# Last layer of a mixture-of-experts trunk: the last expert's rows kept on chip, other rows turned by identity products

## The chip, the cores and the metric

One core of a Trainium2 chip runs the whole kernel. The metric is device time in microseconds (us) of an execution; the median of several runs is given. The engines are TensorE (PE), VectorE (DVE), ScalarE (ACT), GpSimd (POOL) and SyncE (SP), which only issues transfers here; transfers run on 16 DMA engines.

## The reference

The reference is one inference step of a trunk with two layers that share their weights, on 384 tokens of 1024 features (128 context tokens, 256 latent ones), all in float32. A layer has three parallel attention groups and an output projection, and then a mixture of 16 experts, top 2 for each token:

```
weights, experts = router(h2)                         # two of 16 experts per token
for each token s and each of its two experts e:
    a = silu(h2[s] @ w_gate[e]) * (h2[s] @ w_up[e]) * weight[s, e]
    y[s] += a @ w_down[e]                             # 1024 -> 512 -> 1024
x = x + gate_mod * y                                  # gate_mod: one factor per feature, two sets of tokens
# after the second layer
out = x * rsqrt(mean(x * x) + 1e-6) * g_final         # y_prompt (1 x 128 x 1024), y_sample (1 x 256 x 1024)
```

The keys and values of both layers are further outputs.

## The kernel before

The kernel keeps the residual stream transposed in `zT` (features on the partitions, 8 blocks of 128; 384 tokens on the free axis, three tiles t of 128 tokens). In each layer the experts come one after the other. For expert e, POOL gathers up to 128 token rows from the DRAM scratch `hscr` by an indirect DMA (L2344, index `idx`), PE turns them (`tokens`, L1190), and `product` multiplies them with the gate, up and down weights. The weights come through a ring of six slots, filled by SP (L719); each chunk of them is split into a high part, rounded by ACT (L1589), and a low part, subtracted by DVE (L2128), so that each product consists of two groups of high products (L1202, L1203) and one of low ones (L1210). The down product leaves 128 rows of 1024 in two banks of PSUM (`bY`). ACT copies them to `ysb` (`rows_out`, L1619 and L1620), and POOL scatters them by another indirect DMA (L2351) to the DRAM scratch `yscr`, which has two rows for each token, one for each of its two experts (768 rows of 1024). The scatters of even experts count on one semaphore, those of odd ones on another. If the largest count of an expert is over 128, up to two further passes follow (`further_passes`, L585 to L593); every engine reads that count from `cnti` with a `value_load` behind its own part of the first pass and branches. In the runs here no count is over 128, so the else branch runs, which only moves semaphores on.

After the experts ACT waits for all scatters and issues three reads of 1 MB (L1673), tile t into `yl[:, t]`, 128 tokens x 2 rows x 1024. DVE adds the two rows (`add_rows`, L2222). PE turns the sum, four blocks of 128x128 into one bank of PSUM (`turn4`, L791; jobs `y{t}0` and `y{t}1`), and DVE multiplies each block by the gate factor and adds it to `zT` (L2237). In the last layer PE turns `zT` back, again four blocks to a bank (jobs `fo{t}{h}`, L791), ACT squares these banks and sums along the rows (L1680), DVE computes the norm's root by Newton steps from L2246 on and scales the rows (L2253), and SP stores them (L778). Six banks of PSUM go round in a fixed list; for the end of the last layer it is LAST_ROWS: y00, y01, y10, y11, fo00, fo01, y20, y21, fo10, fo11, (two left out), fo20, fo21. PE fills the banks in this order, and a bank is filled again when it has been read out (`s_evac`).

The attention of each layer works through 24 steps, the order of head pairs being PAIR_ORDER = 2, 3, 4, 0, 1, 5, 6, 7 with three tiles each; behind the last step of a pair DVE copies the pair's result to `hT` (`out`, L1953). POOL's own queue holds, in this order around there, a copy of the rotary keys (L2314), the stores of new keys and values (L2323) and later the gathers and scatters of the experts. The start of the experts on PE has covers: matmuls of constants (24 at L1182, six at L1248 behind the first turned tokens) that compute nothing.

## Time and profile before

| | us |
|---|---|
| median of three runs | 1191.17 (1190.04 to 1193.87) |
| the profiled execution's own time | 1189.79 |
| span of the profiled execution | 1186.8 |
| mean granted TensorE clock (1.00 is full speed) | 0.971 |
| PE busy | 1082.7 (91%) |
| DVE busy | 845.7 (71%) |
| ACT busy | 686.4 (58%) |
| POOL busy | 134.7 (11%) |

The span reaches from the first to the last instruction in the trace; the execution's own time has about 3 us around it. The busy times are sums over the whole span. A timeline row gives the start, the length, the engine, the line and operation, the names written and read, the number of instructions taken together (x8), and in brackets how long the engine had been idle before and what released it. The time of a group is from its first instruction's start to its last one's end.

### The profile page before, as it was taken

Reading aid. Unit: us, or ns where it says so; the run is one execution under the profiler, and the core shown is the slowest. Engines: PE = TensorE matmul, PEld = TensorE weight load, DVE = VectorE, ACT = ScalarE, POOL = GpSimd, SP = SyncE. Lnnn points to the kernel's source line nnn. Section 1 sums busy time; section 2 is a strip of 40 time slices with the busy share of each in tenths; the row PEclk is TensorE's granted clock in tenths of the full one; section 3 lists DMA queues with packets and bytes.
Section 4 is the critical chain, followed back from the end, with each engine's and each line's share of the span. In section 5 each row is a group of like instructions: output and inputs, shape, how many; then the busy total and the mean of one; then the engine's idle time right before and its main releaser. Section 6 shows DMA issues by size and latency. Waiting matters only on the chain.

```text
span 1186.8 us, 15919 instructions
## 1 busy us (share of the span) xinstructions
PE 1082.7 (91%) x5931; PEld 837.3 (71%) x5933; DVE 845.7 (71%) x1177; ACT 686.4 (58%) x864; POOL 134.7 (11%) x171
## 2 busy tenths in 40 slices
PE   6999998987999999999979997889699999999982
PEld 3797455764788888888738974468378888888862
DVE  5355356676888888888664544765888888888865
ACT  2324555553677777777514355654467777777751
POOL 0433100501011111110010011000101111111000
PEclk7999999998999999999989999999899999999996
DMA  9998597176699999999789450003569999999904
GB/s 352 329 305 289 177 270 279 37 270 255 231 354 367 356 382 362 377 380 367 271 287 270 145 178 17 1 19 121 230 235 359 372 367 377 372 363 371 340 9 165
DMA packets 81598, 314.87 MB, mean 265 GB/s; under 512 B 22790, under 2 KB 27244, under 8 KB 68732
## 3 DMA queue, kind: packets, MB, share of 16 engines
q1 hardware_dynamic: 65600, 279.29, 65.1%
q0 software_dynamic: 13216, 25.22, 6.4%
q10 hardware_dynamic: 2716, 9.52, 2.1%
q8 instruction: 38, 0.62, 0.2%
q14 instruction: 28, 0.23, 0.1%
HBM read 308.57 MB, written 26.38 MB: 282 GB/s over the span
## 4 chain that ended last, share of the span: by engine, by line
PE 82%; DVE 10%; ACT 4%; issue 3%; DMA 1%; POOL 0%; DVEq 0%; ACTq 0%; PEldq 0%; SPq 0%; POOLq 0%
PE bank L1210 15%; PE bank L1202 15%; PE bank L1203 14%; PE bank L852 3%; PE bank L882 3%; PE bank L878 3%; PE bank L875 3%; PE bank L1054 3%; PE bank L927 2%; PE bank L1190 2%; PE bank L1068 2%; ACT work L1529 2%; PE bank L912 2%; PE bank L909 2%; PE bank L916 2%
## 5 line engine op out<-in xcount | busy, mean ns | idle before, releaser
L1589 ACT ACTIVATE work_r<-ring 128x4096 fp32r<-128x4096 f32 x94 | 341.5, 3633 | 131.4 <-PE bank L1203 102.6
L2128 DVE TENSOR_TENSOR ring_r<-ring,work_r 128x4096 fp32r<-128x4096 f32 x94 | 412.7, 4417 | 0.0
L1202 PE MATMUL bank<-work_r 128*128 128x512 f32 x768 | 307.3, 400 | 4.1 <-DVE work_r L2154 3.8
L1203 PE MATMUL bank<-work_r 128*128 128x512 f32 x768 | 301.4, 392 | 0.0
L1210 PE MATMUL bank<-ring_r,work_r 128*128 128x512 f32 x768 | 197.2, 399 | 4.2 <-DVE ring_r L2128 4.2
L1210 PEld LDWEIGHTS bank<-ring_r,work_r 128*128 128x128 f32 x768 | 144.5, 189 | 38.8 <-DVE ring_r L2128 5.0
L1202 PEld LDWEIGHTS bank<-work_r 128*128 128x128 f32 x768 | 145.5, 189 | 35.5 <-DVE work_r L2154 4.2
L1203 PEld LDWEIGHTS bank<-work_r 128*128 128x128 f32 x768 | 145.0, 189 | 29.8
L2344 POOL DMA_INDIRECT work<-hscr,idx x32 | 33.5, 1047 | 376.9 <-PE bank L1190 271.8
L1925 DVE TENSOR_REDUCE st<-bank 128x2 f32<-128x768 f32 (+1 forms) x48 | 37.4, 779 | 46.3 <-PE bank L1054 36.5
L1446 ACT ACTIVATE work_r<-ring 128x512 fp32r<-128x512 f32 (+1 forms) x48 | 28.8, 604 | 69.2 <-PE bank L882 69.2
L1835 DVE TENSOR_TENSOR ring_r<-ring,work_r 128x512 fp32r<-128x512 f32 (+1 forms) x48 | 31.6, 666 | 48.6 <-ACT work_r L1446 48.6
L2351 POOL DMA_INDIRECT yscr<-work,idx x32 | 32.2, 1006 | 277.2 <-ACT work L1620 277.2
L852 PE MATMUL bank<-ring,sil 128*32 128x512 f32 x384 | 52.8, 675 | 11.0 <-ACT work L1529 5.3
L1340 ACT ACTIVATE work<-bank 128x384 f32<-128x384 f32 (+6 forms) x76 | 35.9, 487 | 44.1 <-PE bank L927 15.0
L2138 DVE TENSOR_TENSOR work_r<-bank,work_r 128x512 fp32r<-128x512 f32 x64 | 41.2, 686 | 27.2 <-ACT work_r L1601 21.2
L1529 ACT ACTIVATE work<-bank,st 128x384 f32<-128x384 f32 (+1 forms) x96 | 48.0, 507 | 17.5 <-DVE st L1925 9.1
L2154 DVE TENSOR_TENSOR work_r<-bank,work_r 128x512 fp32r<-128x512 f32 x32 | 22.1, 692 | 49.3 <-ACT work_r L1613 49.3
L1054 PE MATMUL bank<-work 64*128 64x384 f32 (+3 forms) x192 | 45.9, 454 | 6.1 <-ACT work L1529 4.7
L1068 PE MATMUL bank<-cst,work 128*128 128x128 f32 x224 | 33.9, 279 | 12.6 <-ACT work L1529 9.1
L878 PE MATMUL bank<-work_r,ring_r 128*128 128x384 f32 (+1 forms) x192 | 41.6, 338 | 1.8 <-DVE ring_r L1835 1.8
L875 PE MATMUL bank<-work_r 128*128 128x384 f32 (+1 forms) x192 | 42.6, 343 | 0.0
(245 smaller groups left out, 1494.7 us busy)
## 6 DMA issues: line engine op xcount, KB each, us to landing
ring<-in_w_gate SPq DMA_DIRECT2D x32, 2048.0 KB, 10.2
ring<-in_w_up SPq DMA_DIRECT2D x32, 2048.0 KB, 10.6
ring<-in_w_down SPq DMA_DIRECT2D x32, 2048.0 KB, 10.5
ring<-in_w_ada SPq DMA_DIRECT2D x24, 2048.0 KB, 9.6
ring<-in_w_in SPq DMA_DIRECT2D x4, 2048.0 KB, 17.6
work<-yscr ACTq DMA_DIRECT2D x6, 1024.0 KB, 7.0
ring<-in_w_out SPq DMA_DIRECT2D x4, 1280.0 KB, 7.3
ring<-in_w_in SPq DMA_DIRECT2D x12, 256.0 KB, 6.7
```

Source lines behind the costliest of these rows:

```text
L852: last = mm(b[32 * (k % 4):32 * (k % 4) + 32, :], sil32[:, k, :], w[:, k, :], start=(k < 4), stop=(k >= 4), skip_group_check=True)
L875: mm(b[0:m, 0:T], high[:, k % 4, 0:m], x_high[k], start=(k == 0), stop=False)
L878: mm(b[0:m, 0:T], low[:, k, c:c + m], x_high[k], start=False, stop=False)
L1054: last = mm(b[:, s, 0:n], lhs, rhs, start=True, stop=True)
L1068: last = turn_(b[:, s, c * P:(c + 1) * P], pr[(2 * i + s) % 6][:, c * P:(c + 1) * P], ident)
L1202: mm(b[:], x_hi[:, k, :], hi[:, k, half, :], start=(k == 0), stop=False)
L1203: last = mm(b[:], x_lo[:, k, :], hi[:, k, half, :], start=False, stop=False)
L1210: last = mm(b[:], x_hi[:, k, :], lo[:, k, half, :], start=False, stop=(k == nk - 1))
L1529: ins = A_(pr[(2 * i + s) % 6][:, 0:n], b[:, s], ACT.Exp, bias=st[:, r, 0, s:s + 1], accum_out=st[:, r, 1, s:s + 1])
L1589: A_(w_hi[:, slot % 2, :], ring[slot][:], ACT.Copy).then_inc(s_hi, 1)
L2128: tt(ring_r[slot][:], ring[slot][:], w_hi[:, slot % 2, :].bitcast(F32), ALU.subtract).then_inc(s_lo, 1)
L2138: ins = tt(x_lo[:, 4 * h:4 * h + 4, :], bX[h][:].rearrange("p (k s) -> p k s", k=4), x_hi[:, 4 * h:4 * h + 4, :].bitcast(F32), ALU.subtract)
```

## The change

In the last layer's first pass, the rows of the last expert (15) aren't scattered. ACT copies them to `y_last` on chip. DVE builds a one-hot table `onehot_last` (three tiles of 128x128: entry is 1 where the expert's row s belongs to the token), and PE adds the rows to the turned sums by products with it. So that both can be accumulated in one bank, the sums of the other rows are turned by a plain product with the identity in place of a transpose; each bank takes four of these and four one-hot products (`turn4_and_last`). Since the scratch `yscr` then holds no row of expert 15, POOL clears it ahead of the last layer's experts with a transfer of zeros, and DVE (before it writes over the zeros' place in `hT`) and POOL (before the first scatter) wait for it. In the last layer the three reads are issued by SP, in the branch for the further passes (`rows_back`), and wait for the scatters up to expert 14; DVE adds tile 1 and tile 2 earlier than before. `yl` lies in three places instead of one, the final scale `gfin` in the place of constants that are no longer used. On PE, the `value_load` of the largest count moves from the end of the first pass to its start, behind the six covers.

The diff (without the declarations of semaphores and of one small buffer):

```diff
--- before.py
+++ after.py
@@ -342,7 +343,9 @@
         pr5 = c3(carve(5 * T), 5)
         pr = [pr5[:, 0], pr5[:, 1], pr5[:, 2], pr5[:, 3], pr5[:, 4], kpeT[:, 0:T]]
         sq_sum, sq_new = pr5[:, 0], [pr5[:, 1], pr5[:, 2]]
-        gfin = wqb[:].rearrange("p k n -> p (k n)")[:, 0:D]
+        gfin = cst[:, CONST["cos"][0]:CONST["cos"][0] + D]
+        y_last = wqb[:].rearrange("p k n -> p (k n)")[:, 0:D]
+        onehot_last = wkvb[:, 0:T]
         fsum = st[:, 0, 0:NT, :]
         pt = [c3(wqb[:].rearrange("p k n -> p (k n)")[:, 0:2 * T], 2), c3(wkvb[:, 0:2 * T], 2)]
@@ -397,7 +400,7 @@
         sqr = c3(carve(PIECES * P, 4 * D), PIECES)
-        yl = carve(2 * NT * D, yl_at).rearrange("p (t k d) -> p t k d", t=NT, k=2)
+        yl = [c3(carve(2 * D, 0 if t == NT - 1 else yl_at + 2 * D * t), 2) for t in range(NT)]
         def cv(name):
             a, w = CONST[name]
@@ -609,6 +616,10 @@
         G_PASS = (16 * (NE // 2), 16 * (NE // 2))
         SC_PASS = 16 * (NE // 2)
+
+        def stored_in_first(l):
+
+            return SC_PASS, SC_PASS - (16 if l == DEPTH - 1 else 0)
         def chunk_no(l, p, e, kind):
@@ -762,13 +773,32 @@
                 sp.wait_ge(s_cnt, l + 1)
                 most = sp.value_load(cnti[0:1, 0:1], min_val=0, max_val=T)
+                def rows_back(passes):
+
+                    if passes == 1:
+                        sp.wait_ge(s_y, NE * PASSES * l + NE - 1)
+                    else:
+                        sp.wait_ge(s_y, NE * PASSES * (l + 1))
+                        sp.wait_ge(s_further, (PASSES - 1) * (l + 1))
+                    for k in range(2):
+                        sp.wait_ge(s_sc[k], l * SC_PASS + stored_in_first(l)[k])
+                    for t in range(NT):
+                        sp.dma_start(yl[t], yscr.rearrange("(k t p) d -> t p k d", k=TOPK, p=P)[t]).then_inc(s_yl[t], 16)
+
                 def skip_streams(p, many):
+                    if l == DEPTH - 1:
+                        rows_back(p)
                     for s in s_land2:
                         wait(sp, s, 16 * (MOE_CH // SLOTS) * ((PASSES - 1) * l + p - 1))
                         for _ in range(many):
                             sp.sem_inc(s, 16 * MOE_CH // SLOTS)
-                further_passes(sp, most, stream, skip_streams)
+                def stream_and_rows(p):
+                    stream(p)
+                    if (l, p) == (DEPTH - 1, PASSES - 1):
+                        rows_back(PASSES)
+
+                further_passes(sp, most, stream_and_rows, skip_streams)
             for t in range(NT):
                 for h in range(2):
@@ -1149,6 +1179,8 @@
                     for bk in range(NB):
                         pe.wait_ge(s_evac[bk], sum(JOB[j][0] == bk for j in LIST[:LIST.index((l, "y00") if l else (1, BETWEEN[0]))]))
+                counts = []
+
                 def experts(p):
                     n = PASSES * l + p
@@ -1246,6 +1278,8 @@
                     if p == 0:
                         for _ in range(6):
                             mm(bU[:], onesb[:], swab[:], start=True, stop=True)
+                        pe.wait_ge(s_cnt, l + 1)
+                        counts.append(pe.value_load(cnti[0:1, 0:1], min_val=0, max_val=T))
                     def slots_in_gate():
                         by_slot(1)
@@ -1274,8 +1308,7 @@
                     down(NE - 1, SLOTS - 1)
                 experts(0)
-                pe.wait_ge(s_cnt, l + 1)
-                most = pe.value_load(cnti[0:1, 0:1], min_val=0, max_val=T)
+                most = counts[0]
                 def skip_experts(p, many):
                     pe.wait_ge(s_y, NE * (PASSES * l + p))
@@ -1283,7 +1316,11 @@
                                  (s_y, NE)):
                         pe.sem_inc(s, many * k)
-                further_passes(pe, most, experts, skip_experts)
+                def experts_and_rows(p):
+                    experts(p)
+                    pe.wait_ge(s_ys, NE * (PASSES * l + p + 1))
+
+                further_passes(pe, most, experts_and_rows, skip_experts)
                 done = PASSES * (l + 1)
                 pe.wait_ge(s_xs, done * NE)
@@ -1293,12 +1330,30 @@
                         pe.wait_ge(s_ys, done * NE)
                     ada(j, 1)
-                pe.wait_ge(s_ys, done * NE)
+                if l + 1 < DEPTH:
+                    pe.wait_ge(s_ys, done * NE)
+                else:
+                    pe.wait_ge(s_ys, NE * (PASSES * l + 1))
+                    pe.wait_ge(s_onehot_last, 1)
+
+                def turn4_and_last(j, t, h):
+
+                    b = fill_begin(j)
+                    for k in range(4):
+                        d = slice((4 * h + k) * P, (4 * h + k + 1) * P)
+                        mm(b[:, k * P:(k + 1) * P], yl[t][:, 0, d], ident, start=True, stop=True)
+                        last = mm(b[:, k * P:(k + 1) * P], y_last[:, d], onehot_last[:, t * P:(t + 1) * P], start=False, stop=True,
+                                  skip_group_check=True)
+                    filled(j, last)
+
                 def returned(t):
                     pe.wait_ge(s_ysum, l * NT + t + 1)
                     for h in range(2):
-                        turn4((l, f"y{t}{h}"), lambda k: yl[:, t, 0, (4 * h + k) * P:(4 * h + k + 1) * P])
+                        if l == DEPTH - 1:
+                            turn4_and_last((l, f"y{t}{h}"), t, h)
+                            continue
+                        turn4((l, f"y{t}{h}"), lambda k: yl[t][:, 0, (4 * h + k) * P:(4 * h + k + 1) * P])
                 def turned_out(t):
@@ -1653,7 +1708,13 @@
                         step(i, 0)
                         step(i, 1)
                     step(NE // 2 - 1, 0, last=True)
-                    rows_out(NE - 1, 1, scatters(l, p)[1] + SC_PASS - 16)
+                    if (l, p) == (DEPTH - 1, 0):
+
+                        act.wait_ge(s_y, n * NE + NE)
+                        A_(y_last[:, 0:512], bY[0][:], ACT.Copy)
+                        A_(y_last[:, 512:1024], bY[1][:], ACT.Copy).then_inc(s_ys, 1)
+                    else:
+                        rows_out(NE - 1, 1, scatters(l, p)[1] + SC_PASS - 16)
                 experts(0)
                 act.wait_ge(s_cnt, l + 1)
@@ -1666,11 +1727,12 @@
                 further_passes(act, most, experts, skip_experts)
-                act.wait_ge(s_sc[0], (l + 1) * SC_PASS)
-                act.wait_ge(s_sc[1], (l + 1) * SC_PASS)
-                act.wait_ge(s_further, (PASSES - 1) * (l + 1))
-                for t in range(NT):
-                    act.dma_start(yl[:, t], yscr.rearrange("(k t p) d -> t p k d", k=TOPK, p=P)[t]).then_inc(s_yl[t], 16)
+                if l + 1 < DEPTH:
+                    act.wait_ge(s_sc[0], (l + 1) * SC_PASS)
+                    act.wait_ge(s_sc[1], (l + 1) * SC_PASS)
+                    act.wait_ge(s_further, (PASSES - 1) * (l + 1))
+                    for t in range(NT):
+                        act.dma_start(yl[t], yscr.rearrange("(k t p) d -> t p k d", k=TOPK, p=P)[t]).then_inc(s_yl[t], 16)
                 for j in BETWEEN_LAST + BETWEEN_ROWS if l == 0 else []:
                     ada_row(1, j)
@@ -1946,6 +2008,9 @@
                 def out(nth):
                     pair = PAIR_ORDER[nth]
+                    if l == DEPTH - 1 and pair < 2:
+
+                        v.wait_ge(s_cleared, 16)
                     if pair == 6:
                         v.wait_ge(s_store, 16 * 6 * (l + 1))
@@ -2178,6 +2243,14 @@
                     slots(2)
                     rest(1, 0, place(0, 0)[0])
                     slots(3)
+                    if (l, p) == (DEPTH - 1, 0):
+                        for t in range(NT):
+                            ins = ts(slot_last[:, t:t + 1], slotf[:, NG - 1, EPG - 1, 0:1], BIG + 1 - P * t, None, ALU.add)
+                        ins.then_inc(s_slot_last, 1)
+                        v.wait_ge(s_slot_last, 1)
+                        for t in range(NT):
+                            ins = ts(onehot_last[:, t * P:(t + 1) * P], cv("iota"), slot_last[:, t:t + 1], None, ALU.is_equal)
+                        ins.then_inc(s_onehot_last, 1)
                     gate_weights()
                     v.wait_ge(s_gsl, n + 1)
                     activate(0, 0)
@@ -2219,15 +2292,19 @@
                 def add_rows(t):
                     v.wait_ge(s_yl[t], 16 * (l + 1))
-                    tt(yl[:, t, 0, :], yl[:, t, 0, :], yl[:, t, 1, :], ALU.add).then_inc(s_ysum, 1)
+                    tt(yl[t][:, 0, :], yl[t][:, 0, :], yl[t][:, 1, :], ALU.add).then_inc(s_ysum, 1)
                 for j in BETWEEN_LAST if l == 0 else []:
                     ada(1, j)
                 add_rows(0)
+                if l == DEPTH - 1:
+                    add_rows(1)
                 for t in range(NT):
                     cond = 1 if t == 0 else 0
                     for h in range(2):
-                        if h and t + 1 < NT:
+                        if l == DEPTH - 1 and (t, h) == (0, 1):
+                            add_rows(2)
+                        if h and t + 1 < NT and l + 1 < DEPTH:
                             add_rows(t + 1)
                             for j in BETWEEN_ROWS if (l, t) == (0, 0) else []:
                                 ada(1, j)
@@ -2313,6 +2390,16 @@
                 is_filled(g, (l, "swq2"))
                 nc.gpsimd.tensor_copy(mk[ND:QKD, :, :], kpeT[ND:QKD, :].unsqueeze(1).to_broadcast([RD, MH, TK])).then_inc(s_kpr, 1)
+                if l == DEPTH - 1:
+                    zeros = hT[:, 0:2, :].rearrange("p a b -> p (a b)")[:, 0:512]
+                    g.wait_ge(s_kpr, l + 1)
+                    nc.gpsimd.memset(zeros, 0.0).then_inc(s_zero, 1)
+                    for t in range(NT):
+                        g.wait_ge(s_yl[t], 16 * l)
+                    g.wait_ge(s_zero, 1)
+                    g.dma_start(yscr.rearrange("(p r) (u d) -> p (r u) d", p=P, u=2),
+                                zeros.unsqueeze(1).to_broadcast([P, 2 * TOPK * T // P, 512])).then_inc(s_cleared, 16)
+
                 read_out(g, (l, "rows2"))
                 for name, src in (("new_na_k", rows_o[:, 0:2 * P]), ("new_mla_ckv", rows_o[:, 2 * P:3 * P]),
                                   ("new_swa_k", rows_o[:, 3 * P:4 * P]), ("new_mla_kpe", rows_o[:, 4 * P:4 * P + RD]),
@@ -2346,7 +2433,10 @@
                                                  bounds_check=bound_h, oob_is_err=False).then_inc(gathers(l, p)[0][e % 2], 16)
                         if e < 2:
                             continue
-
+                        if (l, p, e) == (DEPTH - 1, 0, NE + 1):
+                            continue
+                        if (l, p, e) == (DEPTH - 1, 0, 2):
+                            g.wait_ge(s_cleared, 16)
                         g.wait_ge(s_ys, n * NE + e - 1)
                         g.indirect_dma_start(yscr, bass.IndirectOffsetOnAxis(ap=idx[:, e - 2, 1:2], axis=0), ysb[:, e % 2, :], None,
                                              bounds_check=bound_y, oob_is_err=False).then_inc(scatters(l, p)[0][e % 2], 16)
```

The order of PE's instructions at the end of the last layer, before: the last low products of expert 15's down product, then the first two y banks (`cst` holds the identity, `work` the summed rows).

```order
L1210 MATMUL bank<-ring_r,work_r 128x512 x7
L588 UNCONDITIONAL_BRANCH
L592 UNCONDITIONAL_BRANCH [waits s_y] x2
L791 MATMUL bank<-cst,work 128x128 [waits s_ysum,s_ys,s_evac4,s_as,s_xs]
L791 MATMUL bank<-cst,work 128x128 x3
L791 MATMUL bank<-cst,work 128x128 [waits s_evac5]
L791 MATMUL bank<-cst,work 128x128 x3
```

The same place with the change (`wkvb` holds the one-hot table, `wqb` the rows `y_last`):

```order
L1242 MATMUL bank<-ring_r,work_r 128x512 x7
L595 UNCONDITIONAL_BRANCH [waits s_ys]
L599 UNCONDITIONAL_BRANCH [waits s_y] x2
L1344 MATMUL bank<-cst,work 128x128 [waits s_onehot_last,s_ysum,s_ys,s_evac4,s_as,s_xs]
L1345 MATMUL bank<-wkvb,wqb 128x128
L1344 MATMUL bank<-cst,work 128x128
L1345 MATMUL bank<-wkvb,wqb 128x128
L1344 MATMUL bank<-cst,work 128x128
L1345 MATMUL bank<-wkvb,wqb 128x128
L1344 MATMUL bank<-cst,work 128x128
L1345 MATMUL bank<-wkvb,wqb 128x128
L1344 MATMUL bank<-cst,work 128x128 [waits s_evac5]
```

Each bank has eight products where it had four transposes, and the first waits for the one-hot table as well.

The reads of `yscr` before, on ACT, at the end of its program (a row that ends in x2 stands for two instructions):

```order
L1619 ACTIVATE work<-bank 128x512 [waits s_sc_121,s_y]
L1620 ACTIVATE work<-bank 128x512
L588 UNCONDITIONAL_BRANCH
L592 UNCONDITIONAL_BRANCH [waits s_ys] x2
L1673 DMA work<-yscr 128x2x1024 [waits s_further,s_sc1,s_sc0]
L1673 DMA work<-yscr 128x2x1024 x2
L1680 ACTIVATE hT,st<-bank 128x4x128 [waits s_fill2]
```

With the change they stand on SP, behind the last weight transfer. The rows are those of the three branches (two passes more, one more, none); of the groups of reads only one runs, here the last:

```order
L730 DMA ring<-in_w_down 128x4096 [waits s_gd]
L786 DMA work<-yscr 128x2x1024 [waits s_sc0,s_further,s_sc1,s_y]
L786 DMA work<-yscr 128x2x1024 x2
L595 UNCONDITIONAL_BRANCH
L786 DMA work<-yscr 128x2x1024 [waits s_sc0,s_sc1,s_further,s_y]
L786 DMA work<-yscr 128x2x1024 x2
L599 UNCONDITIONAL_BRANCH [waits s_landf0,s_landf1,s_landf2,s_landf3,s_landf4,s_landf5]
L786 DMA work<-yscr 128x2x1024 [waits s_sc1,s_sc0,s_y]
L786 DMA work<-yscr 128x2x1024 x2
L599 UNCONDITIONAL_BRANCH [waits s_landf0,s_landf1,s_landf2,s_landf3,s_landf4,s_landf5]
L808 DMA out_y_prompt<-work 128x512 [waits s_evac2]
```

The reads moved from ACT, where they wait for every scatter, to SP, where only the output's stores stand behind them.

## Rows read from the trace of the kernel before

**Rows 1.** The page, busy time of each engine, share of the span, instructions.

```profile
PE 1082.7 (91%) x5931; PEld 837.3 (71%) x5933; DVE 845.7 (71%) x1177; ACT 686.4 (58%) x864; POOL 134.7 (11%) x171
```

**Rows 2.** Timeline of the span's end: start, length, engine, line, operation.

```profile
1148.00 0.98 POOL L2351 DMA_INDIRECT yscr<-work,idx  x1 [14.48 <-ACT work L1620]
...
1152.76 2.04 PE L1210 MATMUL bank<-ring_r,work_r 128*128 128x512 f32 x8
...
1165.92 1.94 PE L791 MATMUL bank<-cst,work 128*128 128x128 f32 x8 [11.12 <-DVE work L2222]
1167.05 1.13 DVE L2237 SCALAR_TENSOR_TENSOR zT<-bank,modT,zT 128x128 f32<-128x128 f32 x4 [1.38 <-PE bank L791]
...
1172.69 3.19 DVE L2237 SCALAR_TENSOR_TENSOR zT<-bank,modT,zT 128x128 f32<-128x128 f32 x12
...
1172.83 1.09 PE L791 MATMUL bank<-cst,work 128*128 128x128 f32 x8
...
1174.98 0.59 ACT L1680 ACTIVATE hT<-bank 128x512 f32<-128x512 f32 x1
...
1175.65 0.60 ACT L1680 ACTIVATE hT<-bank 128x512 f32<-128x512 f32 x1
...
1176.69 0.60 ACT L1680 ACTIVATE hT<-bank 128x512 f32<-128x512 f32 x1 [0.35 <-PE bank L791]
...
1177.48 0.16 DVE L2246 TENSOR_REDUCE ns<-st 128x3 f32<-128x6 f32 x1 [1.61 <-ACT hT L1680]
```

**Rows 3.** Chain of waits, the same stretch: start, length, what.

```profile
1156.19 3.17 DMA yscr<-work,idx
1159.44 4.98 DMA work<-yscr
1164.44 1.24 DVE work L2222
...
1165.92 1.10 PE bank L791 x4
```

**Rows 4.** Transfers from 1130 to 1187, in 40 equal slices.

```profile
GB/s 0 0 26 35 0 0 0 0 0 0 0 0 0 63 26 11 6 11 6 98 17 98 345 420 417 425 411 92 0 0 0 0 0 0 0 0 256 377 387 85
```

**Rows 5.** Timeline of PE near 640, plain products at full clock.

```profile
638.88 2.84 PE L927 MATMUL bank<-ring,hT 128*128 128x128 f32 x24
```

**Rows 6.** Groups by line and form, PE: count, busy us, mean ns, idle before.

```profile
L830 PE MATMUL bank<-cst,ns 128*128 128x128 f32 x48 | 7.6, 298 | 0.6 <-DVE ns L1743 0.4
```

**Rows 7.** Windows: length, busy PE, PEld, DVE, ACT, POOL, clock, DMA share, GB/s.

```profile
319.20:321.40 2.20, 0.11 (x2) 0.04 (x1) 2.20 (x2) 1.05 (x2) 0.00 (x0) 1.00 1.04 439
322.40:325.90 3.50, 3.50 (x14) 3.02 (x13) 3.46 (x3) 2.65 (x1) 0.00 (x0) 0.51 0.44 89
884.80:886.80 2.00, 0.00 (x0) 0.00 (x0) 2.00 (x2) 0.95 (x2) 0.00 (x0) 1.00 1.02 434
...
1165.90:1172.40 6.50, 4.98 (x23) 4.60 (x24) 5.18 (x14) 0.18 (x1) 0.00 (x0) 0.50 0.46 184
```

**Rows 8.** Timelines of POOL and DVE in the second layer's attention.

```profile
700.05 2.74 POOL L2314 COPY work<-work 32x3072 f32<-32x3072 f32 x1 [6.84 <-PE bank L882]
...
762.65 0.55 DVE L1953 COPY hT<-bank 128x384 f32<-128x384 f32 x1
```

**Rows 9.** Transfers of the whole span: size, median us from issue to landing.

```profile
bscr<-work POOLq DMA_DIRECT2D x1, 1792.0 KB, 18.7
```

**Rows 10.** Timeline of the start of the last layer's experts.

```profile
857.25 0.15 DVE L2170 CAST cnti<-cnt 128x1 int32<-128x1 f32 x1
...
858.07 1.06 PE L1190 MATMUL bank<-cst,work 128*128 128x128 f32 x8
...
860.54 0.50 PE L1202 MATMUL bank<-work_r 128*128 128x512 f32 x1
...
875.99 0.75 DVE L2150 SCALAR_TENSOR_TENSOR work<-bank,gcol,work 128x512 f32<-128x512 f32 x1
...
880.48 0.63 PE L1240 MATMUL bank<-cst,work 128*128 128x128 f32 x4
```

More of the change, by code:

```diff
@@ L297, in build @@
         cnt = sb("cnt", [P, 4])
+        slot_last = sb("slot_last", [P, NT])
         cnti = sb("cnti", [P, 2], I32)
@@ L514, in build @@
         s_further = sem("s_further")
+        s_zero = sem("s_zero")
+        s_cleared = sem("s_cleared")
+        s_slot_last = sem("s_slot_last")
+        s_onehot_last = sem("s_onehot_last")
         s_land = [sem(f"s_land{i}") for i in range(SLOTS)]
@@ L2099, in experts @@
                             v.wait_ge(gathers(l, p - 1)[0][k], gathers(l, p - 1)[1][k] + G_PASS[k])
-                            v.wait_ge(scatters(l, p - 1)[0][k], scatters(l, p - 1)[1] + SC_PASS)
+                            v.wait_ge(scatters(l, p - 1)[0][k], l * SC_PASS + stored_in_first(l)[k] if p == 1 else SC_PASS)
                     rk = te(rankh)
```

## The prediction

> **What bounds the kernel now.** I first read the busy shares: TensorE (PE) is busy 91% of the span [rows 1], so a change that pays has either to take products away or to close one of the few holes in PE's work. This change takes none away; it adds some. So I turned to the timeline of the last 40 us, where the largest hole lies. The products of expert 15 begin their last group at 1152.76 and end at 1154.80 (1152.76 + 2.04), and PE's next work starts at 1165.92 [rows 2]: 11.1 us of nothing. The chain of waits says what fills it [rows 3]: the scatter of expert 15's rows to DRAM, 3.17 us from issue to landing, and the read of the first tile back from there, 4.98 us; then comes an addition of 1.24 us on VectorE (DVE). From 1165.92 to the end it is a relay: a bank of four turned blocks, four multiply-adds on DVE (1.13 us), the next bank, up to the end of the last twelve multiply-adds at 1175.88 (1172.69 + 3.19) [rows 2]. What follows (turn back, square, norm, scaling, stores) takes 10.9 us to the span's end at 1186.8 and isn't touched by the change in any duration. So the whole question is when that last multiply-add ends.
>
> **The earlier read, removed wait.** The scatter of expert 14 is issued at 1148.00, that of expert 15 at 1156.19 [rows 2, 3]. The read waits for the former now, so, with the landing of the last scatter as price for the other, each step up to the first addition moves by 1156.19 - 1148.00 = 8.19 us. SyncE issues it instead of ScalarE; the last weight transfer on its queue went out long before, and nothing stands behind the wait there but the stores of the output. Read at 1151.25 (was 1159.44), first tile there at 1156.25, first addition ended and PE at work at 1165.92 - 8.19 = **1157.73**. The DMA engines are idle just then [rows 4]; at some 417 GB/s a further tile of 1 MB comes every 2.5 us, so the third is there by about 1161.3 and its addition is done 1.2 us later, before its bank is due. Expert 15's own rows need the same two copies as before; these had ended when their scatter was issued at 1156.19 [rows 3], 1.5 us ahead of PE. That wait decides nothing.
>
> **The added products.** Each of the six banks took four transposes and takes eight plain products now, and PE, not the relay, becomes the pace of the tail. Price of a plain fp32 product of 128128128: the group of 24 records of [rows 5] ran in 2.84 us at full clock, so records follow each other by (2.84 - 0.30) / 23 = 0.110 us (0.30 is the last one's own length, by the mean of such matmuls [rows 6]). The code issues 24 products at the line of [rows 6] and the trace has 48 records: two for each product. So a product costs 0.22 us and a bank 8 x 0.22 = 1.77 us. A bank of transposes costs 0.45: eight took 1.09 us at full clock [rows 2], in steps of (1.09 - 0.30) / 7 = 0.113. Up to the last y bank PE has six y banks and two banks of turned-back rows (their place in the order doesn't change): 6 x 1.77 + 2 x 0.45 = 11.5 us. From 1157.73 that is 1169.2; with 0.2 us until DVE may begin and 1.13 us for the last four multiply-adds the relay ends at **1170.6**, 5.3 us before 1175.88. DVE isn't the limit: its 24 multiply-adds (3.19 / 12 each) and the last two additions are 8.8 us in 12.9.
>
> Not all of this reaches the end. Before, the last square on ScalarE (ACT) started 0.81 us after the relay's end, at 1176.69, with ACT free. Now the last four turned-back banks come in a bunch behind the last y bank, the first ready at about 1169.8, and squares follow one another by up to 0.67 us (1174.98, 1175.65 [rows 2]), some 0.62 in the mean: the fourth starts at 1169.8 + 3 x 0.62 = 1171.7 and not at 1170.6 + 0.8 = 1171.4. Gain at full clock: 5.3 - 0.3 = **5.0 us**.
>
> **The clock.** PE resumed its tail at the lower level before: granted 0.50 (1.2 GHz) after the hole of 11.1 us, and still until 1172.4, 6.5 us after work resumed [rows 7]. Now the hole is 1157.73 - 1154.80 = 2.9 us. Of holes of such a size the trace has both outcomes: after one of 2.1 us near 320 the clock was halved for 3.5 us, and after one of 2.0 us at 885 it stayed at 1.00 [rows 7]. This hole is 0.8 us longer than either and far shorter than 11, so I take one halved stretch of 3.4 us: it costs 3.4 / 2 = 1.7 us of PE's time, all on the path. Gain then: 5.0 - 1.7 = **3.3 us**. Bounds of the cost: 0 (never halved, a gain of 5.0) and 6.5 / 2 = 3.3 (halved as long after resuming as before, a gain of 1.7).
>
> **The clearing of the scratch.** POOL sends 3 MB of zeros, behind its copy that ends near 702.8 [rows 8]. The nearest row is a transfer of 1.75 MB to another scratch, 18.7 us in a busier stretch [rows 9]; 3 MB at that rate take 32 us, so it is done by about 736. The first to wait for it is DVE, ahead of the copy at 762.65 [rows 8], the attention work of 60 us being the cover. The stores that stand behind it on POOL's queue are waited for later still. Nothing on the path: 0; had it to be waited for whole it would cost those 32 us, but 26 us of slack lie between.
>
> **The one-hot tables, the early count, the rest.** DVE gets three tiny operations (0.16 us each, as the reduction at 1177.48 [rows 2]) and three of 128128 (at most 0.75 each, the price of the 128512 one that follows them at 875.99): under 2.8 us. PE needs the result of the latter at 880.48 only [rows 10], 3.7 us after its end. Hidden; 0. PE reads the largest count at the start of each layer's experts instead of their end. Its matmul there comes at 860.54 [rows 10], behind six cover products; the trace doesn't show a register load alone at this place. The turning of the first tokens ends at 859.13, 1.41 us ahead, so the cost lies between 0 (hidden behind the covers) and about 1.4 us per layer; I take 0, since the count is written at 857.40, before that turning begins; the end gains nothing by it, as PE's sequencer ran ahead of the products there. POOL issues one scatter fewer, ACT copies the same two halves, and the final scale lands elsewhere: 0.
>
> **Sum.** 1189.79 (the profiled execution's time; its span is 1186.8) - 3.3 = 1186.5 on that execution's own scale; the median of the three runs is 1.38 above it, so 1191.17 - 3.3 = **1187.9**.
>
> **Rivals.** A, the forecast: one halved stretch, 1187.9. B: the clock stays full, 1191.17 - 5.0 = 1186.2; for it the quiet outcome at 885, against it the longer hole. C: halved for 6.5 us after resuming, 1191.17 - 1.7 = 1189.5; for it the row of before, against it that PE now has work without the pauses of before (4.98 of 6.50 us busy then [rows 7]).
>
> D, slower: PE's work in the tail grows, and the lower level lasts through it. Four transposes took 1.10 us in the chain [rows 3] and eight 1.94 at that level [rows 2], so a step is (1.94 - 1.10) / 4 = 0.21 us: 6 x 16 x 0.21 + 8 x 0.21 = 21.8 us from 1157.73, PE is through at 1179.5, the relay ends at 1180.9, 5.0 us later than before: 1196.2. It decides from 2 x 5.0 = 10 us of halved stretch on. For it: PE resumed at 0.50 before and was held there for 6.5 us by less work; against: the hole is a quarter as long, and the clock came back then within those 6.5 us [rows 7].
>
> A dearer product would end on the same side: a bank over 1.77 + 5.0 / 6 = 2.6 us eats the gain. The Trainium skill ("TensorE: Matmul & The Clock Gate", Terms) says that on this chip the transpose mode is 4x faster for FP32. By that rule a product in the place of a transpose would cost 4 x 0.11 = 0.44 us, an estimate from that page and the row, and the time would be near 1196 too. The 48 records for 24 products [rows 6] speak for twice, not four times, so I leave 0.02 for it within D.
>
> E: nothing gained, because the early count and the tables cost at the start of the experts what the tail gives, or the read doesn't start earlier: 1191.2. For it only that these places are new; against it the slack in [rows 8, 10].
>
> **Chances.** A 0.55, B 0.22, C 0.09, D 0.07, E 0.07. A measurement of this kernel tells a difference from none from about 0.3%, 3.6 us, that is under 1187.6 or over 1194.7. A lies at that edge: with its own spread of about 1 us either way (the landing, the bunching, and the runs of before, which lie 1.1 under and 2.7 over their median) 0.4 of it is beyond, 0.22, and nearly all of B, 0.21: faster 0.43. Slower: D, 0.07. Same: 0.50. The range for 8 in 10 reaches from B less 1 us, 1185.2, to E, 1191.0; what D and the edges leave out is under 0.2.
>
> **What would show it.** Right: the read issued by SyncE 3.5 us before the last expert product ends, PE's first y bank 2.9 us after that end, banks of 16 records and 1.8 us at clock 1.00, some 3.4 us of 0.50 in the tail, and the last multiply-add 16 to 18 us after the last expert product (21.1 before). Wrong: a y bank over 2.6 us at full clock (the product's price), 0.50 until the last bank (D), PE waiting for an addition between banks, or the last expert product itself more than 1 us later than 1154.80 (E).

## The result, and the profile after

The changed kernel takes 1182.28 us (median of 4 runs, 1180.96 to 1184.30) against 1191.4 us of the kernel before on the same chips: a ratio of 0.9931, 95% interval 0.9910 to 0.9951, or 8.2 us less (5.8 to 10.7). The forecast was 1187.9 us, with 1185.2 to 1191.0 as its range: the sign is right, the time lies below the range, and the gain is more than twice the 3.3 us that were forecast. The profiled execution took 1182.36 us with a span of 1180.2 us.

The page shows a span 6.6 us shorter, with PE even busier by 3.3 us [rows 1]:

```profile
span 1180.2 us, 16075 instructions
PE 1086.0 (92%) x6003; PEld 843.6 (71%) x6005; DVE 845.3 (72%) x1183; ACT 686.1 (58%) x864; POOL 136.2 (12%) x172
```

One more of its rows is easily passed over. The low products of the experts, which the diff doesn't touch, are shorter in the mean, 394 ns for 399; first the kernel before, then the changed one:

```profile
L1210 PE MATMUL bank<-ring_r,work_r 128*128 128x512 f32 x768 | 197.2, 399 | 4.2 <-DVE ring_r L2128 4.2
```

```profile
L1242 PE MATMUL bank<-ring_r,work_r 128*128 128x512 f32 x768 | 193.8, 394 | 4.2 <-DVE ring_r L2193 4.2
```

The timeline of its end answers to rows 2 and 3:

```profile
1141.86 0.98 POOL L2441 DMA_INDIRECT yscr<-work,idx  x1 [14.32 <-ACT work L1675]
...
1145.10 2.60 SPq L786 DMA_DIRECT2D work<-yscr  x3
...
1146.62 2.01 PE L1242 MATMUL bank<-ring_r,work_r 128*128 128x512 f32 x8
...
1151.72 1.23 DVE L2295 TENSOR_TENSOR work<-work 128x1024 f32<-128x1024 f32 x1 [8.92 <-DMA work<-yscr]
...
1153.21 0.77 PE L1344 MATMUL bank<-cst,work 128*128 128x128 f32 x2 [4.58 <-DVE work L2295]
...
1167.62 1.13 DVE L2314 SCALAR_TENSOR_TENSOR zT<-bank,modT,zT 128x128 f32<-128x128 f32 x4 [0.66 <-PE bank L1345]
...
1169.78 0.61 ACT L1742 ACTIVATE hT<-bank 128x512 f32<-128x512 f32 x1
```

The hole on PE is 4.58 us in place of 11.12, as the change intends. But from the end of the last expert product (1146.62 + 2.01 = 1148.63) to the end of the span it is 31.6 us, and before it was 1186.8 - 1154.80 = 32.0. So in these two executions the stage that the change rebuilds gave 0.4 us, and the last expert product itself ends 6.2 us earlier than before. Nearly all of their difference lies ahead of the change's place. The scatters of layer 0's experts, one for each, show it best; first the kernel before, then the changed one, each with two scatters that are five experts apart (timelines of POOL):

```profile
388.56 1.01 POOL L2351 DMA_INDIRECT yscr<-work,idx  x1 [6.83 <-ACT work L1620]
...
478.60 1.02 POOL L2351 DMA_INDIRECT yscr<-work,idx  x1 [6.83 <-ACT work L1620]
```

```profile
384.30 1.01 POOL L2441 DMA_INDIRECT yscr<-work,idx  x1 [6.82 <-ACT work L1675]
...
473.62 1.02 POOL L2441 DMA_INDIRECT yscr<-work,idx  x1 [6.81 <-ACT work L1675]
```

(478.60 - 388.56) / 5 = 18.01 us for an expert before, (473.62 - 384.30) / 5 = 17.86 now, and so for every expert of the loops in both layers, with the same instructions. Over 14 experts of each layer that is 2 x 1.95 = 3.9 us. Of the rest of the 6.2 us, 0.8 us come in the first 260 us, and 1.5 us are the balance of halved stretches of the clock that fall elsewhere.

### The profile page after: what moved, and what is told of

It is laid out like the page before. It is cut to its first block, busy times and chain, and to the rows that moved or that the text cites. A ratio compares the mean times of both kernels' runs of the same rounds, so it can differ in the third digit from the quotient of the medians.

```text
span 1180.2 us, 16075 instructions
## 1 busy us (share of the span) xinstructions
PE 1086.0 (92%) x6003; PEld 843.6 (71%) x6005; DVE 845.3 (72%) x1183; ACT 686.1 (58%) x864; POOL 136.2 (12%) x172
## 4 chain that ended last, share of the span: by engine, by line
PE 81%; DVE 9%; ACT 4%; issue 3%; DMA 3%; ACTq 0%; POOL 0%; DVEq 0%; PEldq 0%; SPq 0%; POOLq 0%
PE bank L1242 15%; PE bank L1234 14%; PE bank L1235 14%; PE bank L882 3%; PE bank L908 3%; PE bank L1084 3%; PE bank L912 3%; PE bank L905 3%; PE bank L957 2%; PE bank L1222 2%; PE bank L1098 2%; ACT work L1584 2%; PE bank L942 2%; PE bank L939 2%; PE bank L946 2%
## 5 line engine op out<-in xcount | busy, mean ns | idle before, releaser
L1242 PE MATMUL bank<-ring_r,work_r 128*128 128x512 f32 x768 | 193.8, 394 | 4.2 <-DVE ring_r L2193 4.2
L1084 PE MATMUL bank<-work 64*128 64x384 f32 (+3 forms) x192 | 48.3, 468 | 6.1 <-ACT work L1584 4.7
L1098 PEld LDWEIGHTS bank<-cst,work 128*128 128x128 f32 x224 | 25.9, 146 | 23.8 <-ACT work L1584 16.7
## 6 DMA issues: line engine op xcount, KB each, us to landing
ring<-in_w_up SPq DMA_DIRECT2D x32, 2048.0 KB, 10.2
ring<-in_w_in SPq DMA_DIRECT2D x4, 2048.0 KB, 14.6
```

The source lines that it names most:

```text
L1084: last = mm(b[:, s, 0:n], lhs, rhs, start=True, stop=True)
L1098: last = turn_(b[:, s, c * P:(c + 1) * P], pr[(2 * i + s) % 6][:, c * P:(c + 1) * P], ident)
L1242: last = mm(b[:], x_hi[:, k, :], lo[:, k, half, :], start=False, stop=(k == nk - 1))
```

## The experiments

What can make a loop shorter in which the diff changes nothing? Three theories: **placement** (the 12-byte buffer `slot_last`, rounded up by the allocator, moves every buffer behind it by 32 bytes, the work area among them; the gathered rows, the turned operands and the high halves of the weights, `w_hi`, lie there, the ring of weights doesn't move); **early count** (PE's read of the count left the end of the loops' pass); **clock** (halved stretches that happen to fall better).

**The buffer alone, and the change without it.**

```diff
 b_shift, on the kernel before:
         cnt = sb("cnt", [P, 4])
+        shift = sb("shift", [P, NT])
 a_noshift, on the changed kernel:
-        slot_last = sb("slot_last", [P, NT])
+        slot_last = cnt[:, 1:1 + NT]
```

> The kernel before, with nothing changed but an unused buffer of 12 bytes per partition where the change declares its slot_last; every buffer declared behind it, the work area too, moves up by 32 bytes. Placement theory: an expert in the loop takes 17.87 us as in the changed kernel (18.01 before), so 28 of them save 3.9 us, and the time is 3.5 to 5.5 us under the kernel before. Early-count theory (the count read ahead of the loop makes the loop shorter) and clock theory (the gain outside the tail is a matter of which holes halved the clock): 18.01 us per expert, time the same as before within 1.5 us.

> The changed kernel with slot_last laid into three unused columns of cnt, so that no buffer moves. Placement theory: 18.01 us per expert, and only the tail's gain is left: 3.5 to 5.5 us slower than the changed kernel, so 2.5 to 5 us faster than before. Early-count theory: 17.87 us per expert and the time of the changed kernel, 1182. Clock theory: also 1182, with halved stretches at other places.

b_shift ran at a ratio of 0.9949 (0.9932 to 0.9966) to the kernel before: 6.1 us less from an unused buffer. a_noshift ran at 0.9970 (0.9955 to 0.9986): 3.6 us less (1.7 to 5.4), which is what the forecast gave for the change. Their sum, 9.7 us, agrees with the 8.2 us (5.8 to 10.7) of the two together. The scatters of b_shift, then of a_noshift:

```profile
388.65 1.01 POOL L2352 DMA_INDIRECT yscr<-work,idx  x1 [6.82 <-ACT work L1621]
...
477.98 1.02 POOL L2352 DMA_INDIRECT yscr<-work,idx  x1 [6.82 <-ACT work L1621]
```

```profile
388.18 1.01 POOL L2441 DMA_INDIRECT yscr<-work,idx  x1 [6.83 <-ACT work L1675]
...
478.22 1.01 POOL L2441 DMA_INDIRECT yscr<-work,idx  x1 [6.83 <-ACT work L1675]
```

17.87 and 18.01 us. The effect goes with the buffer, both ways, and not with the chip: the profiles of b_shift, a_first and a_best, taken on three chips, all give 17.87 us. Of b_shift's 6.1 us the loops show 3.9; the interval's near end is 4.1, and what more there is was not placed.

**The early count.**

```diff
 a_latecount, on the changed kernel (PE):
-                        pe.wait_ge(s_cnt, l + 1)
-                        counts.append(pe.value_load(cnti[0:1, 0:1], min_val=0, max_val=T))
-                most = counts[0]
+                pe.wait_ge(s_cnt, l + 1)
+                most = pe.value_load(cnti[0:1, 0:1], min_val=0, max_val=T)
```

> The changed kernel with PE's read of the largest count put back behind the first pass. Early-count theory: 18.01 us per expert and about 4 us slower than the changed kernel. Placement theory: 17.87 us, same time as the changed kernel within 1 us, as the end gains nothing by the early read.

17.87 us per expert: the early count has no part in it. The ratio is 0.9948 (0.9925 to 0.9970), 0.9931 with the early count; the intervals overlap, so whether the early read brings a microsecond or two at the end is not settled.

**Which property of the place?** Seven variants, each run once, so that only the time per expert is compared: the kernel before with unused bytes ahead of a part of its memory (64, 96, 128, 160 in place of b_shift's `shift`; b_whi and b_hi32 add 32 ahead of `w_hi` inside the work area, without and with b_shift's buffer; b_all32 puts 32 ahead of the ring):

```diff
+        shift = sb("shift", [P, 16])              # b_shift64; 24, 32, 40 floats in 96, 128, 160
         yl_at = at[0]
+        carve(8)                                  # b_whi, b_hi32
         w_hi = c3(carve(2 * CW, src=work_r), 2)
+        shift = sb("shift", [P, 8])               # b_all32
         ring, ring_r = zip(*(both(f"ring{i}", [P, CW]) for i in range(SLOTS)))
```

> The kernel before with an unused buffer of 64 bytes per partition in place of the 12 (which the allocator rounds to 32). Alignment theory: what counts is the work area's address modulo 64, which is 32 as in the kernel before, so an expert takes 18.01 us. Distance theory: any move away from the old place does it, 17.87 us.

> The kernel before with 32 unused bytes put ahead of w_hi alone inside the work area, so that the high halves of the weights (written by ACT, read by PE and DVE) start at a multiple of 64, with the gathered rows and the small operands left at 32 modulo 64. If the high weights carry the effect: 17.87 us per expert. If the small stationary operands carry it: 18.01 us. In between: both.

> The kernel before with an unused buffer of 96 bytes, so the work area stands at a multiple of 64 again, 64 bytes above where 32 unused bytes put it. If the address modulo 64 is what counts: 17.87 us per expert, as with 32 unused bytes. If each address has its own time (64 unused bytes gave 17.97, not 18.01): some other value.

> The kernel before with 32 unused bytes ahead of the work area and 32 more ahead of w_hi in it: the small operands at a multiple of 64, the high weights at 32 modulo 64 (the reverse gave 18.15). If what counts is that the operands stand at the same place modulo 64: near 18.15 again. If it is the small operands' place: near 17.87. If it is the high weights' place: 18.0 or more.

> The kernel before with 128 unused bytes ahead of the work area. Modulo theory with a step of 128: 18.01 us per expert, as with none. Each address its own: another value between 17.7 and 18.2, but those at 32 modulo 64 (18.01, 17.97) above those at a multiple of 64 (17.87, 17.75).

> The kernel before with 160 unused bytes. Modulo theory with a step of 128: 17.87 us per expert, as with 32. With a multiple of 64 as the rule but for a spread of 0.1: 17.75 to 17.87.

> The kernel before with 32 unused bytes ahead of the ring, so that ring, constants, activations and work area all move alike. Distance theory (how far the work area lies from the ring): 18.01 us per expert, as before. Address theory (where the work area itself lies): 17.87, as with 32 bytes ahead of the work area alone, but for what the ring's own new place does.

| work area moved by (bytes) | `w_hi` moved by | ring moved by | us per expert |
|---|---|---|---|
| 0 (before) | 0 | 0 | 18.01 |
| 32 (b_shift) | 32 | 0 | 17.87 |
| 64 | 64 | 0 | 17.97 |
| 96 | 96 | 0 | 17.75 |
| 128 | 128 | 0 | 17.94 |
| 160 | 160 | 0 | 17.93 |
| 0 (b_whi) | 32 | 0 | 18.15 |
| 32 (b_hi32) | 64 | 0 | 18.02 |
| 32 (b_all32) | 32 | 32 | 18.01 |

Two rows decide. In b_all32 the work area stands at the very address that gave 17.87 us in b_shift, but the ring has moved along, and the time is that of the kernel before:

```profile
384.65 1.01 POOL L2352 DMA_INDIRECT yscr<-work,idx  x1 [6.83 <-ACT work L1621]
...
474.68 1.01 POOL L2352 DMA_INDIRECT yscr<-work,idx  x1 [6.83 <-ACT work L1621]
```

So the work area's address doesn't decide by itself; how operands lie to each other fits. The ring alone was not moved, so two effects that cancel in b_all32 are not excluded. Alignment to 64 bytes, which I had expected next, falls with this row, and with 160 (17.93) beside 96 (17.75). And b_whi shows that `w_hi` alone moved makes it worse; b_shift, with `w_hi` at the same place and the small operands moved too, is 0.28 us faster than b_whi, so that the place of both counts. The places tried span 0.4 us per expert, over 2%:

```profile
390.44 1.01 POOL L2352 DMA_INDIRECT yscr<-work,idx  x1 [6.89 <-ACT work L1621]
...
481.20 1.01 POOL L2352 DMA_INDIRECT yscr<-work,idx  x1 [6.88 <-ACT work L1621]
```

```profile
383.64 1.01 POOL L2352 DMA_INDIRECT yscr<-work,idx  x1 [6.82 <-ACT work L1621]
...
472.40 1.01 POOL L2352 DMA_INDIRECT yscr<-work,idx  x1 [6.82 <-ACT work L1621]
```

(b_whi above, (481.20 - 390.44) / 5 = 18.15; the one with 96 bytes below, 17.75.) In the loop PE multiplies while ACT writes `w_hi` and DVE reads it and writes the ring. That these accesses get in each other's way, depending on their distance, would fit. One row of b_whi's page speaks for it:

```profile
L1211 PE MATMUL bank<-ring_r,work_r 128*128 128x512 f32 x768 | 196.0, 397 | 4.0 <-DVE ring_r L2129 4.0
```

These low products read the small operands and the ring, of which neither has moved in b_whi, and take 397 ns for 399, while the high products, which read `w_hi`, take 403 and 398 ns for 400 and 392. That is a sign; the cause of the effect is argued, not shown.

**The tail.** The changed kernel's tail still has a hole, and a halved clock behind it. First, covers in the hole:

```diff
 a_covers, PE, on the changed kernel:
                 else:
+                    for _ in range(18):
+                        mm(bU[:], onesb[:], swab[:], start=True, stop=True)
                     pe.wait_ge(s_ys, NE * (PASSES * l + 1))
```

> The changed kernel with 18 cover matmuls of constants (128x512, 0.24 us each, 4.4 us) on PE behind expert 15's down product, which keep it at work in the hole of 4.6 us. They compute nothing. Clock theory of the tail: the halved stretch of 6.8 us there goes, the six y banks take 1.77 us each from the start, and the time is 2.5 to 3.5 us under the changed kernel. If the halved stretch is not on the path (the arrival of the tiles paces the tail), it is the same within 1 us.

0.9931 (0.9913 to 0.9948), no difference from the changed kernel over the runs. The clock did stay at 1.00, but I had put in too many covers: they begin 1.35 us late, behind PE's branch, and end only when the first sum has been ready for 2.7 us (1154.48 + 1.23 = 1155.71; PE goes on at 1158.42):

```profile
1154.48 1.23 DVE L2297 TENSOR_TENSOR work<-work 128x1024 f32<-128x1024 f32 x1 [7.14 <-DMA work<-yscr]
1154.53 4.04 PE L1337 MATMUL bank<-swab,onesb 128*128 128x512 bf16 x18 [1.35 <-PEq L1317]
1158.35 1.23 DVE L2297 TENSOR_TENSOR work<-work 128x1024 f32<-128x1024 f32 x1 [2.64 <-DMA work<-yscr]
1158.42 0.38 PE L1346 MATMUL bank<-cst,work 128*128 128x128 f32 x2
```

```profile
1153.20:1158.40 5.20, 3.87 (x18) 1.88 (x19) 1.28 (x2) 1.09 (x2) 0.00 (x0) 1.00 0.93 354
1158.40:1172.00 13.60, 13.60 (x121) 13.25 (x119) 8.97 (x26) 2.63 (x9) 0.00 (x0) 1.00 0.10 40
```

(The last two rows are windows, columns as in [rows 7].) So PE resumes 0.7 us later than in the changed kernel, and the halved stretch, worth 5.2 / 2 = 2.6 us there, is gone. The stage behind the last expert product takes 29.6 us in this profile, against 31.6, as these two add up to. This refutes neither theory: the clock is worth something in the tail, and over the runs 2 us don't show.

The one-hot products don't need the sums, so they can fill the hole themselves:

```diff
 a_first, PE, on the changed kernel:
-    mm(b[:, k * P:(k + 1) * P], yl[t][:, 0, d], ident, start=True, stop=True)
-    last = mm(b[:, k * P:(k + 1) * P], y_last[:, d], onehot_last[:, t * P:(t + 1) * P], start=False, stop=True, ...)
+    # last_rows, for the banks of tiles 0 and 1 ahead of the first wait for s_ysum
+    mm(b[:, k * P:(k + 1) * P], y_last[:, d], onehot_last[:, t * P:(t + 1) * P], start=True, stop=False, ...)
+    # other_rows, behind that wait
+    last = mm(b[:, k * P:(k + 1) * P], yl[t][:, 0, d], ident, start=False, stop=True, ...)
 a_first2, PE, on a_first:
-                    for t in range(1, NT):
-                        returned(t)
-                        turned_out(t - 1)
-                    turned_out(NT - 1)
+                    returned(1)
+                    for h in range(2):
+                        last_rows(2, h)
+                        if h == 0:
+                            pe.wait_ge(s_ysum, l * NT + 3)
+                        other_rows(2, h)
+                        turned_out(h)
+                    turned_out(2)
```

> The changed kernel with the one-hot products of tiles 0 and 1 (16 products, 3.5 us) moved ahead of the wait for the first addition, as the first of their accumulation; the identity products follow when the tiles are there. They need only expert 15's rows, which are on chip 3.5 us before PE resumes. Theory that PE's work and its clock pace the tail: 3.5 us less work behind the wait and a hole of 1.2 us for 4.6, so the halved stretch in the tail goes too: 3.5 to 7 us under the changed kernel. Theory that the tiles' arrival and DVE pace it: 0 to 2 us.

> As a_first, and the third tile's first y bank goes ahead of the first turned-back banks on PE (y20, fo00, fo01, y21, fo10, fo11), so that PE works on it while DVE still has the multiply-adds of tile 0 and 1. If DVE paces the tail then: 0.5 to 1.5 us under a_first. If PE still does: the same within 0.5 us.

In both, expert 15's rows reach the output only in part, with the same instructions in the same order: each of a bank's four blocks opens the accumulation anew. 0.9916 (0.9901 to 0.9930) and 0.9917 (0.9898 to 0.9935). In the profiles the stage behind the last expert product takes 26.5 and 26.1 us, against 31.6 in the changed kernel, and has no halved stretch up to the relay's end. Over the runs the gain on the changed kernel is only 1.8 us, less than expected, and the intervals overlap, so it isn't shown; why the runs give less than the two profiles stays open. The second order is no faster than the first.

```diff
 a_best, on a_first2, PE:
+    ... onehot_last[:, t * P:(t + 1) * P], start=(k == 0), stop=False, ...
+                    for t in range(2):
+                        last_rows(t, 0)
+                        last_rows(t, 1)
+                        returned(t)
 and DVE:
-                if l == DEPTH - 1:
-                    add_rows(1)
 ...
-                        if l == DEPTH - 1 and (t, h) == (0, 1):
-                            add_rows(2)
+                        if l == DEPTH - 1 and (t, h) in ((0, 1), (1, 0)):
+                            add_rows(t + 1)
 a_best_act, on a_best, ACT ahead of the copies to y_last (and not on SP):
+                        with act.If(largest < P + 1):
+                            ...
+                            for k in range(2):
+                                act.wait_ge(s_sc[k], l * SC_PASS + stored_in_first(l)[k])
+                            for t in range(NT):
+                                act.dma_start(yl[t], yscr.rearrange("(k t p) d -> t p k d", k=TOPK, p=P)[t]).then_inc(s_yl[t], 16)
```

> As a_first2, with the tail in the order in which its inputs come: PE does tile 0's one-hot products, then its identity products, then tile 1's; DVE does the multiply-adds of tile 0's first bank before it waits for tile 1. Each bank's first product alone opens the accumulation, so that all rows are kept. If DVE's waits for the tiles pace the tail: the last multiply-add ends 0.7 to 1.3 us earlier after the last expert product than in a_first2 (14.6 us there), and the time is 9.5 to 12.5 us under the kernel before. If PE paces it: no difference from a_first2.

> As a_best, with the three reads issued by ACT ahead of its copies of expert 15's rows. If it is SP's issuing that lets the tiles land late (5.2 to 6.6, 8.7 and 11.6 us after the first issue; 5.0, 7.5 and 10.1 on ACT in the kernel before): tiles as on ACT, 1 to 2 us under a_best. If the transfers themselves are slower there (two scatters and the last weights are near): the same as a_best within 0.5 us.

0.9903 (0.9875 to 0.9931) and 0.9901 (0.9877 to 0.9925). The relay ends 14.6 us after the last expert product in a_best, just as in a_first2: a miss, PE paces it. In both, its products begin 1.46 us after the last expert product and run without a gap up to the last y bank. And the reads land no earlier from ACT (5.7, 8.2 and 11.2 us after the first issue) than from SP (5.3, 9.0, 11.5), so SP isn't what made them late. In a_best's timeline the one-hot products (L1344) run beside the first addition, and at the end DVE waits for PE, not for a tile:

```profile
1155.56 2.02 PE L1344 MATMUL bank<-wkvb,wqb 128*128 128x128 f32 x16 [1.46 <-PEq L1317]
1155.82 1.23 DVE L2307 TENSOR_TENSOR work<-work 128x1024 f32<-128x1024 f32 x1 [7.55 <-DMA work<-yscr]
...
1167.54 1.13 DVE L2324 SCALAR_TENSOR_TENSOR zT<-bank,modT,zT 128x128 f32<-128x128 f32 x4 [1.18 <-PE bank L1352]
```

```diff
 a_best96, on a_best:
-        slot_last = sb("slot_last", [P, NT])
+        slot_last = sb("slot_last", [P, 24])[:, 0:NT]
```

> As a_best, with slot_last enlarged to 96 bytes, so that the work area stands where an expert took 17.75 us. Tail and place are separate: 31 times 0.12 us, 3 to 4 us under a_best, 13 to 16 us under the kernel before, and 17.75 us per expert. If the place matters otherwise in the changed kernel: 17.87 and the time of a_best.

0.9877 (0.9850 to 0.9905): 14.6 us under the kernel before, median 1176.19 us, at 17.75 us per expert. The point estimate lies below the changed kernel's 0.9931 by 6.4 us, and the two intervals don't touch. This version beats both the kernel before and the changed one. As a_best alone (0.9903) isn't clear of the changed kernel, the runs don't tell how much of this gain is the tail's and how much the place's.

## Why the prediction was wrong, by its own steps

- **The step that failed** is "The one-hot tables, the early count, the rest", with its 0. It priced the operations that the edits add and not where the new buffer puts everything declared behind it. In its place the runs show 0.14 us less for each expert, 3.9 us over the loops of both layers; over the runs the buffer alone (b_shift) gives 6.1 us (4.1 to 8.1). None of the rivals A to E has it.
- **The sum for the tail** agrees with the runs: 3.3 us forecast, 3.6 (1.7 to 5.4) in a_noshift, which is the change without the move. The profiles show that this is in part luck. The read went out 3.5 us ahead of the last product's end (1148.63 - 1145.10), as worked out. But in a_noshift's profile the stage behind the last product gave 32.00 - 29.65 = 2.35 us, and the last multiply-add ended 18.2 us after that product, 20.1 in the changed kernel, where 16 to 18 had been named as the sign of being right:

```profile
1155.61 2.04 PE L1242 MATMUL bank<-ring_r,work_r 128*128 128x512 f32 x8
...
1161.21 0.46 PE L1344 MATMUL bank<-cst,work 128*128 128x128 f32 x2 [3.56 <-DVE work L2295]
...
1174.71 1.12 DVE L2314 SCALAR_TENSOR_TENSOR zT<-bank,modT,zT 128x128 f32<-128x128 f32 x4 [0.66 <-PE bank L1345]
```

(1155.61 + 2.04 = 1157.65; the span is 1187.3.) What is missing is in the next two sizes: 0.6 us of hole and 0.3 us at the end. In the changed kernel the hole is 1.7 us too long and the halved stretch costs 0.9 us more than forecast, which leaves the 0.4 us of its profile.

- **The first tile's landing** was mis-sized: 4.98 us from [rows 3], 6.60 here and 5.63 in a_noshift, whence a hole of 4.58 and 3.56 us for 2.93. The engine that issues it is not why, as a_best_act shows; what slows it there stays open.
- **The end behind the relay** is 11.5 us for 10.9 (1180.2 - 1168.75 against 1186.8 - 1175.88): the squares bunch, 0.6 us where I had 0.3.
- **The product** held: 48 records for 24 products on each line, a pair every 0.22 us at full clock, twice the 0.11 us of a transpose [rows 2]. The Trainium skill ("TensorE: Matmul & The Clock Gate", Terms) has the transpose mode 4x faster for FP32, from which the prediction's estimate was 0.44 us; this case doesn't bear it out. Two rows of the changed kernel's chain of waits:

```profile
1160.45 0.22 PE bank L1344 x2
1160.68 0.22 PE bank L1345 x2
```

- **The clock** went either way, as the rivals had it. In a_noshift one stretch of 3.4 us, the forecast A; in the changed kernel's profile 6.7 us, 5.2 of them with PE at work, between A (3.4) and C (6.5). First a_noshift, then the changed kernel (windows, columns as in [rows 7]):

```profile
1161.80:1165.20 3.40, 3.40 (x18) 3.40 (x18) 1.93 (x4) 0.00 (x0) 0.00 (x0) 0.50 0.52 200
```

```profile
1151.70:1158.40 6.70, 5.19 (x24) 5.22 (x25) 3.85 (x7) 0.00 (x0) 0.00 (x0) 0.50 0.54 213
```

- **D**, the slow rival, did not come. Of the nine profiles with the change's tail or a variant of it, three had a halved stretch there, and the clock was back within 6 us of PE's resuming; in the six others it stayed at 1.00 up to the relay's end.
- **The clearing** landed 11.8 us after its issue, at 708.6 in the changed kernel, far from its first waiter; 25 to 32 had been allowed. That it costs nothing isn't settled, though. A halved stretch begins between 716 and 736 in 7 of 9 profiles with the clearing and in 3 of 9 without; PE's holes ahead of it are the same. In the changed kernel's profile it lasts 10.2 us, and the same instructions take 733.01 - 708.69 = 24.3 us, 20.7 in the kernel before (737.25 - 716.52); first before, then changed:

```profile
716.52 0.71 PE L1054 MATMUL bank<-work 96*128 96x128 f32 x4 [0.68 <-ACT work L1340]
...
737.25 0.88 PE L1068 MATMUL bank<-cst,work 128*128 128x128 f32 x6 [0.69 <-ACT work L1529]
```

```profile
708.69 0.71 PE L1084 MATMUL bank<-work 96*128 96x128 f32 x4 [0.68 <-ACT work L1395]
...
733.01 0.87 PE L1098 MATMUL bank<-cst,work 128*128 128x128 f32 x6 [0.70 <-ACT work L1584]
```

Whether the clearing has a part in these 3.6 us is open.

## What to carry to other kernels

A change that declares a buffer also moves every buffer behind it: compare a loop that the diff doesn't touch, expert by expert, before any of the gain is put down to the change, and run the buffer alone. Where engines stream through the same memory, try a few offsets by themselves. Work that doesn't need the late input (here the one-hot products) belongs ahead of the wait: in the profiles the stage took 26 us for 31.6, at full clock up to the relay's end, where covers of a fixed number overshot.

## What I had not expected of the hardware

The place of operands relative to each other is worth 17.75 to 18.15 us on a loop of identical instructions, by steps of 32 bytes, with no simple rule in the nine places tried. Moving the ring and the work area together changes nothing (18.01 us). The steps that differ are those of PE's products, by 2 ns of some 0.23 us each on the average (0.14 us over an expert's 72 products of 512 columns). It is small in a single row, but it is there: eight low products take 2.04 us before [rows 2] and in a_noshift, 2.01 in the changed kernel and 1.98 in the one with 96 bytes, and their mean on the page goes from 399 to 394 ns.
